# A hybrid decoder step: other order of the sample group's stages, output gates of the modulation moved back

**Profile.** How to read it: one execution, slowest core, us unless ns; L and a number is a source line. 1 busy time by engine, 2 the same in 40 slices (tenths; PEclk the granted TensorE clock), 3 DMA queues, 4 the chain that set the end, 5 groups by cost and what they waited for, 6 DMA issues and landing times.

```text
span 1892.6 us, 38569 instructions; the slowest of 8 cores (1871.2 to 1892.6 us)
## 1 busy us (share of the span) xinstructions
PE 1375.1 (73%) x12806; PEld 1121.3 (59%) x12806; DVE 1059.7 (56%) x1905; ACT 892.3 (47%) x1777; POOL 390.7 (21%) x479
## 2 busy tenths in 40 slices
PE   7844565554468778978887897798789788778760
PEld 7843343442457666766766676676667567657650
DVE  0111456552456755766675576667567667766640
ACT  1000222222566756566665656656565665555430
POOL 0010123220013213222321322131132223223200
PEclk9866666657787788988989798888889879888785
DMA  9897167523531143444445244344434435433449
GB/s 222 215 170 151 40 101 113 93 87 122 178 123 58 51 130 101 128 151 123 135 139 157 83 120 161 113 124 151 135 105 119 151 100 146 145 102 101 145 134 28
DMA packets 140239, 234.44 MB, mean 124 GB/s; under 512 B 48409, under 2 KB 49841, under 8 KB 139490
## 3 DMA queue, kind: packets, MB, share of 16 engines
q1 hardware_dynamic: 136074, 210.68, 39.8%
q0 software_dynamic: 1152, 18.12, 7.4%
q10 hardware_dynamic: 2824, 3.17, 0.7%
HBM read 236.34 MB, written 31.85 MB: 142 GB/s over the span
## 4 chain that ended last, share of the span: by engine, by line
PE 35%; DVE 22%; ACT 18%; issue 14%; DMA 5%; SPq 2%; DVEq 1%; ACTq 1%; POOL 0%; POOLq 0%
PE pv L181 21%; PE pa L181 14%; DVE sb_acc L173 5%; ACT L190 2%; DMA sb_stg<-wblk 2%; ACT sb_NN L190 2%; DMA sb_wf<-w_ada 2%; ACT sb_acc L190 2%; DVE sb_TT L163 1%; ACT sb_junk L190 1%; ACT sb_hTp L190 1%; DVE pv L163 1%; ACT sb_den L190 1%; SPq L1601 1%; DVE sb_yh L163 1%
## 5 line engine op out<-in xcount | busy, mean ns | idle before, releaser
L181 PE MATMUL pv<-sb_hTp,sb_wr 128*128 128x256 bf16 x1696 | 229.0, 295 | 1.7 <-ACT sb_hTp L190 1.4
L181 PE MATMUL pa<-sb_hTp,sb_wr 128*128 128x256 bf16 x1440 | 198.6, 301 | 39.5 <-ACT sb_thz L190 22.0
L181 PEld LDWEIGHTS pv<-sb_hTp,sb_wr 128*128 128x128 bf16 x1696 | 175.8, 106 | 41.3 <-issue 8.7
L181 PEld LDWEIGHTS pa<-sb_hTp,sb_wr 128*128 128x128 bf16 x1440 | 150.6, 108 | 72.7 <-issue 42.9
L190 ACT ACT_TABLE_LOAD x80 | 102.6, 1283 | 64.7 <-PE pa L181 12.8
L190 ACT ACTIVATE sb_NN<-pa 128x512 bf16<-128x512 f32 x193 | 110.8, 596 | 19.9 <-PE pa L181 18.6
L173 DVE SCALAR_TENSOR_TENSOR sb_acc<-sb_QKr,sb_pconv,sb_acc 128x256 f32<-128x256 f32 x192 | 87.2, 495 | 55.0 <-ACT sb_acc L190 47.3
L163 DVE TENSOR_TENSOR sb_TT<-sb_TT,pv 128x512 bf16<-128x512 bf16 x128 | 88.0, 688 | 45.7 <-PE pv L181 26.9
L181 PE MATMUL pv<-sb_TT,sb_NN 128*128 128x128 bf16 x640 | 66.6, 231 | 59.0 <-DVE sb_TT L163 58.9
L181 PE MATMUL pa<-sb_NN 128*128 128x128 bf16 x772 | 76.4, 233 | 31.3 <-ACT sb_NN L190 15.0
L181 PEld LDWEIGHTS pv<-sb_TT,sb_NN 128*128 128x128 bf16 x640 | 43.3, 102 | 68.9 <-issue 68.5
(11 more groups left out here) (571 smaller groups left out, 3471.3 us busy)
## 6 DMA issues: line engine op xcount, KB each, us to landing
sb_wr<-wblk SPq DMA_DIRECT2D x272, 512.0 KB, 4.5
wblk<-wblk_in POOLq DMA_DIRECT2D x34, 512.0 KB, 11.6
sb_stg<-wblk SPq DMA_DIRECT2D x34, 512.0 KB, 7.4
sb_wf<-w_ada SPq DMA_DIRECT2D x24, 512.0 KB, 9.6
sb_xh<-xall SPq DMA_DIRECT2D x16, 512.0 KB, 5.2
sb_xp<-xall SPq DMA_DIRECT2D x16, 512.0 KB, 4.5
y<-sb_xp SPq DMA_DIRECT2D x16, 512.0 KB, 3.0
sb_HsR<-S SPq DMA_DIRECT2D x8, 256.0 KB, 9.0
```

What stands on the lines that cost most here:

```text
L181: return pe.matmul(out, lhsT=lhsT, rhs=rhs, start=start, stop=stop, skip_group_check=True)
```

**Old kernel.**

- time, median of 3 runs: 1902.39 us (1898.9 to 1904.7)
- the profiled execution's own time: 1893.73 us
- its span, slowest core (8 cores): 1892.6 us (1871.2 to 1892.6)
- busy: PE, DVE, ACT, POOL: 73%, 56%, 47%, 21% of the span
- chain that ended last: PE, DVE, ACT, issue, DMA: 35%, 22%, 18%, 14%, 5%
- w_ada blocks: 24 x 512 KB, 9.6 us each to landing
- pieces (staging): 34 DMAs of up to 512 KB, 7.4 us each to landing

**Computes.**

```python
ada_shift, ada_scale, ada_gate = split(silu(c) @ w_ada + b_ada, 3)
h = rmsnorm(x, g_norm) * (1 + ada_scale) + ada_shift
p = h @ w_in
p_shift, z_a, qk_pre, v_b, o_b, i_b, f_b, z_b, gl_a, gl_b = split(p)
r, k, v, wl, al = split(p_shift + mu_shift * (prev - p_shift))
y_a, S_T = rwkv7_mix(r, k, v, wl, al, S0, ...)        # branch A, 8 heads
out_a = y_a * silu(z_a)
qk = silu(conv(qk_pre))                               # branch B, 8 heads
hb, C_T, n_T, m_T = mlstm_chunkwise(q, k, v_b, i_b, log_sigmoid(f_b), C0, n0, m0)
out_b = sigmoid(o_b) * head_rmsnorm(hb) * silu(z_b)
merged = sigmoid(gl_a) * (out_a @ w_up_a) + sigmoid(gl_b) * (out_b @ w_up_b)
x = x + ada_gate * (merged @ w_out)
```

**Change tried.** The eight gate blocks of the modulation leave the prologue. They are multiplied two at a time in four new stages `ada`, after the first stages of RWKV pair 0, and their results go through the ring of PSUM buffers. The first 16 blocks use five buffers, the last eight four of them; the fifth is where the RWKV state is loaded. The projection of z_a (blocks 29 to 32) leaves the shifted projection and becomes the last of the projections that now stand between the mLSTM pairs; so do those of gi 2 and 3. Its casts come later, and those in the prologue are gated by every second w_ada block instead of every third. RWKV pairs 0 and 1 are interleaved with convolution and gates, pairs 2 and 3 with all four mLSTM pairs. Cut to its core:

```diff
-GATES = ((2, 1), (5, 2), (8, 3), (11, 4), (14, 5), (17, 6), (19, 7), (21, 8), (22, 9))
+GATES = ((2, 1), (4, 2), (6, 3), (8, 4), (10, 5), (12, 6), (14, 7))
 NF = 5
+def wf_of(blk):
+    return blk % NF if blk < 16 else (blk - 15) % (NF - 1)
@@ pe_prologue
-    for blk in range(24):
...
-        if blk == 15:
-            pe_head(k)
+    for blk in range(16):
+        pe_ada(k, blk, k.ada[blk // 8][:, blk % 8 * 17:blk % 8 * 17 + 17]).then_inc(*m.put("ada", blk))
+    pe_head(k)
+def pe_ada(k, blk, out):
+    pe = k.nc.tensor
+    pe.wait_ge(*k.m.at(f"wf{wf_of(blk)}", blk))
+    ws = k.wf[wf_of(blk)][:].rearrange("p (k n) -> p k n", n=128)
+    for kk in range(8):
+        i = mm(pe, out, ws[:, kk, :], k.sT[:, kk, :], start=kk == 0, stop=kk == 7)
+    return i
+def pe_S_ada(k, q):
+    pb = k.RV.fill(k.nc.tensor, "ada", q)[:, 0, :]
+    for j in range(2):
+        i = pe_ada(k, 16 + 2 * q + j, pb[:, j * 17:j * 17 + 17])
+    i.then_inc(k.RV.full, 1)
@@ pe_S_sh
-    pe.wait_ge(*m.at("gT"))
...
-    pe_proj_tm(k, 0)
+def dve_S_ada(k, q):
+    v, V, RV = k.nc.vector, k.V, k.RV
+    pb, q2 = RV.take(v)[:, 0, :], slice(2 * q, 2 * q + 2)
+    tt(v, k.GT[:, q2, :], pb[:, 0:34].rearrange("p (k s) -> p k s", s=17), k.bgT[:, q2].unsqueeze(2).to_broadcast([128, 2, 17]), ALU.add).then_inc(*V.frees(RV))
+    if q == 3:
+        v.wait_ge(*V.last)
+        cp(v, k.GTx.rearrange("p k (s t) -> p k s t", t=8), k.GT[:, :, 1:17].unsqueeze(3).to_broadcast([128, 8, 16, 8])).then_inc(*V.put("gT"))
@@ sp_S_begin
     sp_pieces(k, 2)
-    sp.wait_ge(*m.at('ada', 23))
+    sp.wait_ge(*m.at("ada", 15))
     sp_S_state(k, "S", 0)
-    sp_pieces(k, 4)
+    for blk in range(16, 20):
+        sp_ada(k, blk)
+    sp_pieces(k, 3)
     sp.wait_ge(*m.at('hT', 0))
     sp.dma_start(out=k.hTf2[0:48, 0:1024], in_=k.conv0).then_inc(*m.dma('cv0'))
-    sp_pieces(k, 7)
+    for blk in range(20, 24):
+        sp.wait_ge(*k.RV.filled("ada", (blk - 20) // 2))
+        sp_ada(k, blk)
+    sp_pieces(k, 5)
+def in_turn(*threads):
+    both = sorted(((i + 0.5) / len(th), n, it) for n, th in enumerate(threads) for i, it in enumerate(th))
+    return [it for _, _, it in both]
 def sample_order():
-    order = [("sh",), ("vt",), ("r1", 0), ("shl",), ("gates",)]
-    rw, ml = [], []
+    order = [("sh",), ("vt",), ("r1", 0), ("r2", 0), ("r3", 0), ("r3b", 0), ("ada", 0), ("shl",), ("ada", 1), ("cv",), ("ada", 2), ("ada", 3), ("gates",)]
+    rw, ml = [[], []], []
     for hp in range(4):
-        rw += [("r1", hp)] if hp else []
-        rw += [("r2", hp), ("r3", hp), ("r3b", hp), ("r9", hp, 0), ("r4", hp), ("r9", hp, 8), ("r5", hp), ("r8k", hp), ("r6", hp, 0), ("r6", hp, 1), ("r6", hp, 2)]
-        rw += [("r7", hp), ("r8", hp), ("r11", hp), ("r10", hp, 0), ("r12", hp), ("r10", hp, 8)]
+        r = [("r1", hp), ("r2", hp), ("r3", hp), ("r3b", hp)] if hp else []
+        r += [("r9", hp, 0), ("r4", hp), ("r9", hp, 8), ("r5", hp), ("r8k", hp), ("r6", hp, 0), ("r6", hp, 1), ("r6", hp, 2)]
+        rw[hp // 2] += r + [("r7", hp), ("r8", hp), ("r11", hp), ("r10", hp, 0), ("r12", hp), ("r10", hp, 8)]
         ml += [("m1", hp), ("m2", hp), ("m3", hp, 0), ("m3", hp, 8), ("m4", hp), ("m7", hp), ("m5", hp), ("m6", hp), ("m8", hp)]
-    rw, ml = rw + [("rend",)], ml + [("mend",)]
-    order += [("cv",), ("qk",), ("tap", 0), ("tap", 1), ("cvs", 0), ("tap", 2), ("cvs", 1), ("tap", 3), ("cvs", 2), ("cs",), ("tm", 1), ("tm", 2), ("tm", 3), ("if",), ("g4",)]
-    both = sorted([((i + 0.5) / len(rw), 0, it) for i, it in enumerate(rw)] + [((i + 0.5) / len(ml), 1, it) for i, it in enumerate(ml)])
-    return order + [it for _, _, it in both]
+        ml += [("tm", (2, 3, 0)[hp])] if hp < 3 else []
+    once = [("qk",), ("tap", 0), ("tap", 1), ("cvs", 0), ("tap", 2), ("cvs", 1), ("tap", 3), ("cvs", 2), ("cs",), ("tm", 1), ("if",), ("g4",)]
+    return order + in_turn(rw[0], once) + in_turn(rw[1] + [("rend",)], ml + [("mend",)])
```

More of the change, by code:

```diff
@@ L28 @@
 W_COLS += [c + 128 * b for c in (4240, 1664, 3200) for b in range(4)]
-CASTS = [(1, 2, 0), (7, 2, 0), (3, 2, 1), (9, 2, 1), (5, 2, 2), (11, 2, 2), (0, 1, 2), (29, 2, 3), (31, 2, 3)] + [(b, 2, 4) for b in range(13, 21, 2)]
-CASTS += [(b, 2, 5) for b in (33, 35, 21, 23, 25, 27)] + [(NBLK, 1, 5)] + [(b, 2, 6) for b in range(37, 69, 2)]
-GATES = ((2, 1), (5, 2), (8, 3), (11, 4), (14, 5), (17, 6), (19, 7), (21, 8), (22, 9))
+CASTS = [(1, 2, 0), (7, 2, 0), (3, 2, 1), (9, 2, 1), (5, 2, 2), (11, 2, 2), (0, 1, 2)] + [(b, 2, 3) for b in range(13, 21, 2)]
+CASTS += [(33, 2, 4), (35, 2, 4), (NBLK, 1, 4)] + [(b, 2, 5) for b in (21, 23, 25, 27, 29, 31)] + [(b, 2, 6) for b in range(37, 69, 2)]
+GATES = ((2, 1), (4, 2), (6, 3), (8, 4), (10, 5), (12, 6), (14, 7))
 NF = 5
+def wf_of(blk):
+    return blk % NF if blk < 16 else (blk - 15) % (NF - 1)
 def cast_of(b):
@@ L279, in memory_samples @@
     k.Hr = Box()
-    k.Hr.in_, k.Hr.H0, k.Hr.D, k.Hr.out = ring("HsR", (128, 16, 64)), ring("H0R", (128, 16, 64)), ring("DR", (128, 16, 64)), ring("HoR", (128, 16, 64))
-    assert ring.at <= k.wf_at + NF * 4096
+    k.Hr.H0, k.Hr.D, k.Hr.out = ring("H0R", (128, 16, 64)), ring("DR", (128, 16, 64)), ring("HoR", (128, 16, 64))
+    k.Hr.in_ = Place(k.nc, k.wf_at + (NF - 1) * 4096)("HsR", (128, 16, 64))
     k.idh, k.rowmb = sb("idh", (128, 64)), sb("rowmb", (128, 16), BF16)
@@ L355, in memory_psum @@
     k.QV = Ring(nc, "prompt_dve", halves[1:])
-    k.ada = [v[1][:, 0:512], v[1][:, 512:1024], v[2][:, 0:512]]
+    k.ada = [v[1][:, 0:512], v[1][:, 512:1024]]
 def sl_(e):
@@ L850, in act_S_sh @@
     act_proj_fm(k, lambda c0, n4: k.PSb[:, c0:c0 + n4, :], 13)
-    act_proj_tm(k, 0)
 def act_S_vt(k):
@@ L1501, in pool_prologue @@
     for blk, upto in GATES:
-        g.wait_ge(*m.at(f"wf{blk % NF}", blk))
+        g.wait_ge(*m.at(f"wf{wf_of(blk)}", blk))
         pool_casts(k, upto)
     g.wait_ge(*m.at("w0", 0))
-    pool_casts(k, 13)
+    pool_casts(k, 11)
     g.wait_ge(*m.at("w2", 2))
@@ L1513, in pool_S_r4 @@
     cp(g, s.NM[0][:, 1, :, :], s.ATb[:, :, 0:128]).then_inc(*G.put("NMp", 0, hp))
-    if hp < 3:
-        pool_casts(k, (23, 29, 34)[hp])
+    pool_casts(k, (20, 26, 32, 36)[hp])
 def pool_S_r8k(k, hp):
@@ L1530, in pool_S_r8k @@
     if hp < 3:
-        pool_casts(k, (26, 32, 36)[hp])
+        pool_casts(k, (23, 29, 34)[hp])
 def pool_S_tap(k, j):
@@ L1583, in sp_prologue, with sp_ada @@
     sp.dma_start(out=k.pgate[:], in_=k.pg).then_inc(*m.dma("consts"))
-    for blk in range(24):
+    for blk in range(16):
         if blk >= NF:
             sp.wait_ge(*m.at("ada", blk - NF))
-        sp.dma_start(out=k.wf[blk % NF][:], in_=k.w_ada[blk]).then_inc(*m.dma(f"wf{blk % NF}", blk))
+        sp_ada(k, blk)
     sp.wait_ge(*m.at("csig"))
     sp.dma_start(out=k.XY[0:16, 0:SHIFT_W], in_=k.shift0).then_inc(*m.dma('sh0'))
+def sp_ada(k, blk):
+    k.nc.sync.dma_start(out=k.wf[wf_of(blk)][:], in_=k.w_ada[blk]).then_inc(*k.m.dma(f"wf{wf_of(blk)}", blk))
 def sp_S_state(k, what, hp):
@@ L1665, in sp_samples @@
         elif name == "qk":
-            sp_pieces(k, 9)
-        elif name == "tm" and at[0] == 1:
-            sp_pieces(k, 10)
+            sp_pieces(k, 6)
+        elif name == "tm":
+            sp_pieces(k, {1: 8, 2: 9, 3: 10, 0: 11}[at[0]])
         elif name == "shl":
@@ L2929, in pe_program @@
     pe_prologue(k)
-    sample = {"gates": pe_S_gates, "sh": pe_S_sh, "vt": pe_S_vt, "shl": pe_S_shl, "r1": pe_S_r1, "r2": pe_S_r2, "r3": pe_S_r3, "r4": pe_S_r4, "r5": pe_S_r5, "r6": pe_S_r6, "r7": pe_S_r7, "r8": pe_S_r8, "r9": pe_S_r9, "r10": pe_S_r10, "r11": pe_S_r11, "r12": pe_S_r12, "tm": pe_S_tm, "qk": pe_S_qk, "cv": pe_S_cv, "cvs": pe_S_cvs, "if": pe_S_if, "g4": pe_S_g4, "m1": pe_S_m1, "m2": pe_S_m2, "m3": pe_S_m3, "m4": pe_S_m4, "m5": pe_S_m5, "m6": pe_S_m6, "m7": pe_S_m7, "m8": pe_S_m8}
+    sample = {"gates": pe_S_gates, "ada": pe_S_ada, "sh": pe_S_sh, "vt": pe_S_vt, "shl": pe_S_shl, "r1": pe_S_r1, "r2": pe_S_r2, "r3": pe_S_r3, "r4": pe_S_r4, "r5": pe_S_r5, "r6": pe_S_r6, "r7": pe_S_r7, "r8": pe_S_r8, "r9": pe_S_r9, "r10": pe_S_r10, "r11": pe_S_r11, "r12": pe_S_r12, "tm": pe_S_tm, "qk": pe_S_qk, "cv": pe_S_cv, "cvs": pe_S_cvs, "if": pe_S_if, "g4": pe_S_g4, "m1": pe_S_m1, "m2": pe_S_m2, "m3": pe_S_m3, "m4": pe_S_m4, "m5": pe_S_m5, "m6": pe_S_m6, "m7": pe_S_m7, "m8": pe_S_m8}
     for name, *at in k.sorder:
@@ L2964, in dve_program @@
     dve_head(k)
-    sample = {"gates": dve_S_gates, "sh": dve_S_sh, "shl": dve_S_shl, "rend": dve_S_rend, "r1": dve_S_r1, "r2": dve_S_r2, "r3": dve_S_r3, "r3b": dve_S_r3b, "r4": dve_S_r4, "r5": dve_S_r5, "r6": dve_S_r6, "r7": dve_S_r7, "r8k": dve_S_r8k, "r8": dve_S_r8, "r11": dve_S_r11, "r12": dve_S_r12, "cv": dve_S_cv, "qk": dve_S_qk, "cvs": dve_S_cvs, "tap": dve_S_tap, "cs": dve_S_cs, "if": dve_S_if, "g4": dve_S_g4, "mend": dve_S_mend, "m1": dve_S_m1, "m2": dve_S_m2, "m3": dve_S_m3, "m4": dve_S_m4, "m5": dve_S_m5, "m6": dve_S_m6, "m7": dve_S_m7, "m8": dve_S_m8}
```

(1 more changed line is left out.)

**Effect.** Change in run time: +2.3%.

The changed kernel takes 1945.18 us (median of 4, 1939.52 to 1950.36) against 1903.2 us before: a ratio of 1.0228, 95% interval 1.0202 to 1.0254. It is slower by 42 us. The medians here are over all runs; the ratios leave out runs over 1.5% above the kernel's fastest and runs in which one die's cores, at a lower granted clock (0.72 to 0.78 in place of some 0.81), take over 1% longer (two runs of experiment 3 have such a clock on one die and are still in).

A forecast was written before the change was run, and what follows sets the result against it. The prediction took DMA to bound the head and the chain through in-order stages to bound what follows; 5 + 10 + 30 - 26 = 19 us gained against 1903.2 us gave 1883 us, between 1860 and 1906.

The forecast's parts named there:

- the head: Samples up to the q/k projection: DMA-bound, with gate blocks and z weights moved away, a net gain of 5 us.
- The head is bound by DMAs: Head: shifted projection's last piece takes 33.22 us to land; TensorE idle from 140 to 160 us at DMA share 0.95.
- The projection ends 20 to 25 us earlier: Head: taking half the gate blocks and the z weights out of the DMA's way brings the projection's end forward 20 to 25 us.
- The 24 us of TensorE: Head: gate blocks' products, largely under DMA time, return beside RWKV pair 0's first stages and waits; net gain 5 us.
- Middle: Four rounds of 51.3 us become two RWKV pairs beside convolution and gates, two beside four mLSTM pairs: 10 + 30 - 26 us.
- 10 us from mb: Middle: VectorE's mb, 12.9 us beside GpSimd's work, loses some 5 us in each of the first two pairs.
- 30 from the convolution's idle time: Middle: filling the convolution's idle time with RWKV gives some 30 us.
- 26 given back by longer rounds: Middle: two rounds that each hold two mLSTM pairs are about 13 us longer each, taking 26 us back.
- The sum of 14 us: Middle: its terms together, 10 us from mb plus 30 from convolution idle time minus 26 for longer rounds.
- The other side: Samples: gate blocks uncovered in TensorE's order, two-mLSTM-pair rounds of 75 us, end at 1915 us; slower by over 0.3%: 0.20.

The follow-up runs named there:

- experiment 3: Changed kernel with the RWKV and mLSTM pairs back in the old order, gate blocks still moved, pieces issued earlier to suit: 1960.35 us, 1.0311 of before.

**Why the prediction was wrong.**

The main cause of the 42 us is the move of the eight gate blocks of the modulation: with these put back into the prologue and the rest of the change kept, the kernel took 1904.9 us, 1.0032 of before (0.9996 to 1.0067). The step of the prediction that failed is the head, the part up to the q/k projection: it was to gain 5 us and lost 42 (its last copy of q/k starts at 181.2 us before and 222.9 after, medians of the eight cores). The loss has two halves, one after the other. First, the shifted projection, on which all of RWKV waits, ended 21 us later, at 154.3 us instead of 133.4: four gate blocks were queued on SyncE ahead of its last piece, 256 KB, which so fell behind eight casts (GpSimd's DMAs that turn weights into bf16) that take 75% of the DMA engines' time, and TensorE waited 44.57 us for it on core 0. With that piece alone put ahead of the blocks the projection ended at 111.4 us, and the kernel took 1908.45 us. Second, from there to q/k it took 68.6 us instead of 47.8, for the blocks' products, 25.70 us of TensorE on core 0, now stood in its order between the two: with 7/8 of these products left out it took 48.8 us, and the kernel 1922.05 us. The two gains, 37 and 23 us, are more than the 42 us lost. With the piece early the projection ends not only where it did before but 22 us sooner, and of that TensorE gives some back by standing idle for gate blocks (8.28 us on one core).

Point by point:

- *The head is bound by DMAs.* Right; but the prediction took the piece that lands for 33.22 us, at 130.53 us, for the last of the shifted projection. It was that of the z projection: before, the shifted projection ended at 133.4 us (median of the cores), ahead of that piece's landing. TensorE of the kernel before, core 3, shows it: the shifted projection's last matmuls end at 133.89 us, and what waits for the late piece is z's, with another operand as weights and 512 columns.

```profile
129.92 3.97 PE L181 MATMUL pa<-sb_hT,sb_stg 128*128 128x128 bf16 x40 [18.90 <-DMA sb_stg<-wblk]
...
163.99 3.55 PE L181 MATMUL pa<-sb_stg,sb_hT 128*128 128x512 bf16 x8 [27.03 <-DMA sb_stg<-wblk]
```

  What z's move frees is the RWKV chain behind the projection: RWKV's tanh came at 146.1 us with the gate blocks put back, and at 143.9 with the small piece of i/f weights (32 KB) issued early as well, against 166.4 before. In the changed kernel the late piece took all of this away again (165.9 us).
- *The projection ends 20 to 25 us earlier, as half of the gate blocks and the z weights leave the DMAs' way.* It ended 21 us later. The prediction counted megabytes that leave and not the order in which the rest is queued: the change put 2 MB that nothing needed before 175 us ahead of 256 KB that everything waited for. With that order put right the projection did end 22 us earlier than before (111.4 us), so the size was there to be had, though the wait that it was read from was another's.
- *The 24 us of TensorE ran under the DMAs' time and come back beside the waits for pieces, a net gain of 5 us in the head.* They came back in the chain. From tanh to q/k it took 14.8 us before and 57.0 after; RWKV's first stages, the transposes and the gates are part of the rest (34.7 us with the blocks back). In the prologue these products had run from 78.76 to 102.78 us, while pieces and casts were on their way. They were not free there either: SyncE issued the RWKV state load and the last pieces only when they were done, as the chain of the kernel before shows (core 3, start us, length us, what).

```profile
78.76 24.02 PE pv L181 x128
102.84 0.74 SPq L1601
103.63 17.09 SPq L1601
120.91 8.59 SPq L1573
130.53 33.22 DMA sb_stg<-wblk
```

  After the move TensorE was idle on core 0 from 108 to 152 us, while the DMAs were full, and began the products at 175 us, when the DMAs had been idle since 160 us at the latest.
- *Middle: 10 us from mb, 30 from the convolution's idle time, 26 given back by longer rounds.* mb is a VectorE operation on 128x2048 elements, held to be slowed by GpSimd's work beside it; a round is the time from one RWKV pair to the next. The sizes of two terms were good or better: a round with two mLSTM pairs took 64.85 us, 13.6 longer than 51.3, and mb fell from a median of 11.6 us to 4.5. The 30 us stood in the sum without a row. The sum of 14 us did not appear in the time: from q/k to the samples' y it took 276.8 us before, 283.1 after, and 279.3 with the gate blocks back, while the first stages of one RWKV pair had moved out of this part. One reason is a wait of 29.09 us for the 32 KB of i/f weights, queued behind a state load; issued earlier, it let the gates come 21 us sooner, but the time fell only from 1945.18 to 1941.27 us. With both put right the part took 272.3 us and the ratio of the times is 1.0000 (0.9961 to 1.0039). The median over all cores and runs is 13 us less than before there (1875.4 against 1888.6 us); the slowest core, which makes the time, is not, and in the profiled run it is the one on which the shifted projection's last piece came behind the casts (it ended at 159.8 us). Where the rest of the convolution's 30 us went stays open.
- *The other side: gate blocks uncovered and rounds of 75 us, 1915 us.* The first half of it happened. The round with two mLSTM pairs did not stretch so far (62.8 to 68.7 us over the cores; 65.1 to 77.3 where the gate blocks were put back and the small piece was issued early), and the late piece, which the prediction did not see, cost 21 us of the head; the time ended 30 us above 1915.

**What to carry to other kernels.**

Before work is moved out of a stretch bound by DMAs, ask which engine stood idle there: TensorE work that overlapped the DMAs costs its full time wherever they are not busy. What a moved load is queued ahead of matters more than how many bytes leave; put the transfer that ends the wait first, and look at what its neighbour's arrival releases. And before a wait is credited to a product, see in the timeline which matmuls follow it. Where the time is that of the slowest of eight cores, look at the others too: one core with a late transfer can hide what the rest gained.

**What the runs showed of the hardware that was not expected.**

One issue of a DMA can hold SyncE for a long time: with the RWKV state load ahead of it, one gate block's issue took 54.63 us on core 1 of the changed kernel (four took 58.56 us), and all that SyncE had to issue stood behind it. On the other seven cores the same four took 5.37 to 10.73 us. Later, four of the same kind took 10.34 us on core 0.

```profile
84.50 54.63 SPq L1612 DMA_DIRECT2D sb_wf<-w_ada  x1
```

The gate blocks' f32 products run at two rates, and the granted clock of TensorE alone does not say at which. With the blocks in the prologue, on core 7, the granted clock was 1.00 (2.4 GHz) between 82 and 109 us, and 128 of them took 27.33 us, 214 ns each; in the changed kernel, on core 0, it was 0.50 (1.2 GHz) between 195 and 209 us, and 64 took 13.83 us, 216 ns each. But on core 2 of the changed kernel 32 of them took 3.72 us, 116 ns each, at a granted clock of 1.00. The rows are of core 7, core 2 and core 0, in this order:

```profile
81.88 27.33 PE L186 MATMUL pv<-sb_sT,sb_wf 128*128 128x17 f32 x128
```

```profile
182.35 3.72 PE L186 MATMUL pv<-sb_sT,sb_wf 128*128 128x17 f32 x32
```

```profile
195.19 13.83 PE L186 MATMUL pv<-sb_sT,sb_wf 128*128 128x17 f32 x64
210.37 3.75 PE L186 MATMUL pv<-sb_k_ident,sb_GT 128*128 128x128 f32 x16 [1.35 <-DVE sb_Ho L182]
```

So the slow rate was seen at both levels and the fast one only at 1.00; what decides at 1.00 stays open. The transposes with 128 columns right behind them took 3.75 us for 16 there, at 0.50, and 2.05 us in the kernel with the blocks back, on core 7, at 1.00. "TensorE: Matmul & The Clock Gate" of the Trainium skill, section "Part 1: The HAM clock gate (the "warmup" mystery)", says that the half clock is the idle default and activity lifts it; the granted clock of 0.50 through the idle stretch from 120 to 140 us agrees. The products themselves do not: in the kernel before, on core 3, the granted clock fell to 0.50 at 82 us, while TensorE was busy with them throughout, and stayed there up to 102 us.

```profile
core 3: us, PE busy (x) PEld busy (x) DVE busy (x) ACT busy (x) POOL busy (x), PEclk, DMA share, GB/s
78.00:82.00 4.00, 4.00 (x36) 4.00 (x35) 1.94 (x2) 0.60 (x1) 0.49 (x1) 1.00 1.03 136
82.00:102.00 20.00, 20.00 (x97) 20.00 (x96) 0.51 (x1) 0.00 (x0) 0.97 (x2) 0.50 1.02 215
```

The move did not make the products much dearer, then: all 128 took 25.70 us on core 0 of the changed kernel, 24.02 us before, and 27.33 us on core 7 of the kernel with the blocks back.
